# Last result stored by blocks, and the root of the third layer's norm applied to its units as they leave PSUM

**Profile.** One profiled execution on the slowest core, in us unless ns is written; L12 is line 12 of the kernel. 1 busy time (PEld: TensorE's weight loads), 2 busy tenths in 40 slices (PEclk: granted clock), 3 DMA queues, 4 the chain that ended last, 5 costly groups with the idle time before them and its releaser, 6 DMA issues. The chain is left out here.

```text
span 2568.1 us, 47717 instructions
## 1 busy us (share of the span) xinstructions
PE 2306.6 (90%) x17886; PEld 1915.2 (75%) x17886; DVE 1252.7 (49%) x1964; ACT 1105.8 (43%) x1868; POOL 743.6 (29%) x818
## 2 busy tenths in 40 slices
PE   7998999999759999999958769978899989999987
PEld 6956666666658999999947769968897566666657
DVE  4133555655343666666663236652311445655652
ACT  3065544544333555444443136662312644444431
POOL 2143322322221222222222314542111532322311
PEclk9998999999879999999958879988999999999998
DMA  4011433433221111111003011101112033433432
GB/s 151 17 44 36 118 111 103 119 99 112 99 75 75 52 52 44 52 52 52 27 11 124 8 58 38 54 2 60 66 41 83 27 98 99 121 97 107 120 126 94
DMA packets 103268, 187.59 MB, mean 73 GB/s; under 512 B 15610, under 2 KB 84220, under 8 KB 101780
## 3 DMA queue, kind: packets, MB, share of 16 engines
q1 hardware_dynamic: 103060, 184.81, 22.7%
HBM read 164.84 MB, written 19.92 MB: 72 GB/s over the span
## 5 line engine op out<-in xcount | busy, mean ns | idle before, releaser
L1328 POOL TENSOR_TENSOR latents_t_lo<-pages_t,latents_t_hi 128x256 fp32r<-128x256 f32 x256 | 187.1, 731 | 550.1 <-ACT latents_t_hi L1543 549.2
L1685 DVE TENSOR_REDUCE sums<-w_uq 128x8 f32<-128x512 f32 x256 | 175.1, 684 | 279.6 <-ACT w_uq L1551 279.1
L2004 PE MATMUL ps<-normed_hi,w_hi 128*128 128x344 f32 x768 | 260.9, 340 | 30.5 <-DMA g_norm<-in_hgrn_g_norm 27.2
L2004 PE MATMUL ps<-normed_hi,w_lo 128*128 128x344 f32 x768 | 251.5, 327 | 0.0
L2004 PE MATMUL ps<-normed_lo,w_hi 128*128 128x344 f32 x768 | 251.2, 327 | 0.0
L1406 PE MATMUL ps<-w_uk_hi,latents_t_hi 128*128 128x512 f32 x512 | 236.1, 461 | 10.3 <-POOL latents_t_lo L1328 10.3
L1551 ACT ACTIVATE w_uq<-ps 128x512 f32<-128x512 f32 x256 | 152.8, 597 | 213.6 <-PE ps L1406 212.6
L1406 PE MATMUL ps<-w_uk_hi,latents_t_lo 128*128 128x512 f32 x512 | 204.3, 399 | 0.0
L1406 PE MATMUL ps<-w_uk_lo,latents_t_hi 128*128 128x512 f32 x512 | 204.0, 398 | 0.0
L332 PE MATMUL ps<-src_hi,w_hi 128*128 128x344 f32 x576 | 126.0, 328 | 58.5 <-POOL w_lo L303 58.5
L2004 PEld LDWEIGHTS ps<-normed_hi,w_hi 128*128 128x128 f32 x768 | 149.7, 195 | 35.7 <-DMA g_norm<-in_hgrn_g_norm 27.8
(11 more groups left out here) (320 smaller groups left out, 5431.0 us busy)
## 6 DMA issues: line engine op xcount, KB each, us to landing
pages_t<-in_pages_t SPq DMA_DIRECT2D x256, 208.0 KB, 2.6
pages<-in_pages SPq DMA_DIRECT2D x256, 128.0 KB, 2.1
w_slots<-in_w_hgrn SPq DMA_DIRECT2D x32, 512.0 KB, 3.6
w_slots<-in_w_mla_in SPq DMA_DIRECT2D x18, 512.0 KB, 3.6
x_home<-residual SPq DMA_DIRECT2D x2, 4128.0 KB, 15.1
w_slots<-in_w_rg SPq DMA_DIRECT2D x16, 512.0 KB, 3.3
residual<-in_x SPq DMA_DIRECT2D x8, 516.0 KB, 8.2
residual<-in_x SPq DMA_DIRECT2D x1, 4128.0 KB, 13.7
```

The source lines that it names most:

```text
L1328: nc.gpsimd.tensor_tensor(lat_lo[:, g % DEPTH, :, :].rearrange("p k t -> p (k t)"), ring[:, g % RING, 0:KVL], lat_hi[:, g % DEPTH, :, :].r ...
L1685: nc.vector.tensor_reduce(ss[:, b % 2, p, :], sq[:, g % 2, :].rearrange("p (h d) -> p h d", h=H), AX.X, ALU.add).then_inc(ssum, 1)
L2004: mm = nc.tensor.matmul(bank[:, 0:TT], w[:, slot, kk, :], x[:, kk, cols], start=(kk == 0 and m == 0), stop=(kk == KD - 1 and m == 2))
```

**Timings so far.**

| what | value |
|---|---|
| median of 3 executions | 2567.84 us (2567.36 to 2569.38) |
| the profiled execution: its own time / its span | 2569.87 us / 2568.1 us |
| TensorE matmul busy | 2306.6 us (90% of the span) |
| VectorE / ScalarE / GpSimd busy | 1252.7 / 1105.8 / 743.6 us |
| 1545 to 1695 us (RG-LRU heads): TensorE busy, granted clock | all of it, 1.00 |
| same stretch, each 25 us: VectorE / ScalarE / GpSimd busy | 15.4 to 17.7 / 16.0 to 17.1 / 13.4 to 14.7 us |
| drains of units 1, 3, 4, 5 of one head begin (ScalarE) | 1592.77, 1600.34, 1604.11, 1607.89 us |
| TensorE's wait for `w_lo` within the first head, 1522.9 to 1526.8 us | 4.0 us |
| granted clock 1520 to 1524 / 1524 to 1527 / 1527 to 1530 / 1530 to 1534 us | 1.00 / 0.69 / 0.50 / 0.75 |
| 512 KB load of a weight slot, issue to landing (median) | 3.6 us |
| last VectorE instruction begins, takes | 2555.03, 1.23 us |

**Reference program.**

```python
def rmsnorm(x, g):
    return x * lax.rsqrt(mean(x * x, axis=-1, keepdims=True) + EPS) * g

for li in range(4):
    h = rmsnorm(x, norm_g[li])
    x = x + mixer[li](h)          # out-projection included

def rglru_layer(h, ...):          # li == 2
    xb, gate = split(h @ w_in, 2)
    y = conv_b + sum(xpad[:, j:j + s] * conv_w[j] for j in range(4))   # xpad: xb with its history
    r = sigmoid(y @ w_a + b_a);  i = sigmoid(y @ w_x + b_x)            # per head of 128 channels
    log_a = -8 * r * softplus(-lam);  a = exp(log_a)
    u = sqrt(-expm1(2 * log_a)) * (i * y)
    hs = associative_scan(a, u)
    return (hs * silu(gate)) @ w_out
```

**Patch.** Two independent edits. The last out-projection writes each block of `x` to DRAM as soon as it is drained, in its own stage, and the stage behind it is gone. In front of the RG-LRU layer `h` is no longer made: the layer's projections take `x` times the gain, and the root (kept in `h`'s last block) is multiplied in when a unit leaves PSUM. For that the drains move from ScalarE (copies) to VectorE (products), at new places in its order.

```diff
 class Norm:
     def root(self, act):
-        for k in range(self.BY_POOL):
+        for k in range(self.BY_POOL if self.scaled else 0):
             nc.scalar.activation(c.h[:, k, :], c.x[:, k, :], ACT.Copy, scale=c.gains[:, self.layer, k:k + 1]) \
     def scale_first(self, pool):
+        if not self.scaled:
+            return
     def scale_rest(self, dve):
+        if not self.scaled:
+            return
 def streamed_projection(...):          # sync engine
+            def store(m):
+                sp.wait_ge(drained, m + 1)
+                sp.dma_start(x_out[:, m, :], c.x[:, m, :]).then_inc(stored, 16)
+            if x_out is not None:
+                for m in range(2, blocks):
+                    sp.wait_ge(w_lo_done, m - 1)
+                    sp.dma_start(ws[:, m % 2, :, :], w[m]).then_inc(w_landed[m % 2], 16)
+                    if m >= 4:
+                        store(m - 4)
+                for m in range(blocks - 4, blocks):
+                    store(m)
+                sp.wait_ge(stored, 16 * blocks)
+                return
 def rglru_heads(...):                  # scalar engine: all drain_unit calls removed
             for kk in range(KD):
-                nc.scalar.activation(h_hi[:, kk, :], c.h[:, kk, :], ACT.Copy).then_inc(h_hi_done, 1)
+                nc.scalar.activation(h_hi[:, kk, :], c.x[:, kk, :], ACT.Copy,
+                                     scale=c.gains[:, layer, kk:kk + 1]).then_inc(h_hi_done, 1)
 def rglru_heads(...):                  # vector engine
+            def drain_unit(h, u, n):
+                ...
+                nc.vector.tensor_tensor((xb if kind == 0 else graw)[:, u, lo + t * TT:lo + (t + 1) * TT],
+                                        c.ps[:, n % 2, 0:TT], c.rstd[:, cols], ALU.mult).then_inc(unit_drained, 1)
             def head(h, u, following, after):
+                if following is not None:
+                    drain_unit(following, 1 - u, 0)
+                    drain_unit(following, 1 - u, 1)
                 dve.wait_ge(a2_done, h + 1)
                 ...
                 if following is not None:
+                    drain_unit(following, 1 - u, 2)
                     convolution(following, 1 - u)
+                    drain_unit(following, 1 - u, 3)
                 dve.wait_ge(u_done, h + 1)
                 ...
+                if following is not None:
+                    drain_unit(following, 1 - u, 4)
+                    drain_unit(following, 1 - u, 5)
...
+            for n in range(NU):
+                drain_unit(0, 0, n)
             dve.wait_ge(loads, 48)
             convolution(0, 0)
             heads(dve, head)
...
-def store_residual(c):
...
-            sp.dma_start(dram["o_x"], c.x[:, :, :]).then_inc(stored, 16)
-            sp.wait_ge(stored, 16)
```

More of the change, by code:

```diff
@@ L81, in __init__ @@
         self.ps = ctx.enter_context(nc.psum_tensor("ps", [P, 8, 512], F32))
+        self.rstd = self.h[:, KD - 1, :]
     def eps(self, rows=P):
@@ L146, with __init__ @@
     BY_POOL = 3
-    def __init__(self, c, st, layer):
-        self.c, self.layer = c, layer
+    def __init__(self, c, st, layer, scaled=True):
+        self.c, self.layer, self.scaled = c, layer, scaled
         self.sq = st.sb("squares", [P, 2, T])
         self.acc = st.sb("square_sums", [P, T])
-        self.rstd = st.sb("rstd", [P, T])
+        self.rstd = st.sb("rstd", [P, T])[:, :] if scaled else c.rstd
         self.squared = st.sem("squared")
@@ L194, in root @@
         act.wait_ge(self.summed, 1)
-        nc.scalar.activation(split_tiles(self.rstd[:, :]), c.ps[:, 0:NT, 0:TT], ACT.Ln,
+        nc.scalar.activation(split_tiles(self.rstd), c.ps[:, 0:NT, 0:TT], ACT.Ln,
                              scale=1.0 / D, bias=c.eps()).then_inc(self.logged, 1)
         act.wait_ge(self.logged, 1)
-        nc.scalar.activation(self.rstd[:, :], self.rstd[:, :], ACT.Exp, scale=-0.5).then_inc(self.rstd_ready, 1)
+        nc.scalar.activation(self.rstd, self.rstd, ACT.Exp, scale=-0.5).then_inc(self.rstd_ready, 1)
     def scale_first(self, pool):
+        if not self.scaled:
+            return
         pool.wait_ge(self.rstd_ready, 1)
@@ L203, in scale_first @@
         for k in range(self.BY_POOL):
-            self.c.nc.gpsimd.tensor_tensor(self.c.h[:, k, :], self.c.h[:, k, :], self.rstd[:, :], ALU.mult)
+            self.c.nc.gpsimd.tensor_tensor(self.c.h[:, k, :], self.c.h[:, k, :], self.rstd, ALU.mult)
     def scale_rest(self, dve):
         c = self.c
+        if not self.scaled:
+            return
         dve.wait_ge(self.rstd_ready, 1)
@@ L210, in scale_rest, with streamed_projection @@
             c.nc.vector.scalar_tensor_tensor(c.h[:, k, :], c.x[:, k, :], c.gains[:, self.layer, k:k + 1],
-                                             self.rstd[:, :], op0=ALU.mult, op1=ALU.mult)
-def streamed_projection(c, w, blocks, kt, src, drain, norm_layer=None, also_load=None, x_back=None, x_in=None):
+                                             self.rstd, op0=ALU.mult, op1=ALU.mult)
+def streamed_projection(c, w, blocks, kt, src, drain, norm_layer=None, also_load=None, x_back=None, x_in=None, scaled=True, x_out=None):
     nc = c.nc
@@ L235, in streamed_projection @@
         x_landed = [st.sem(f"x_landed{n}") for n in range(KD // 2)] if x_in is not None else []
-        norm = None if norm_layer is None else Norm(c, st, norm_layer)
+        stored = st.sem("stored")
+        norm = None if norm_layer is None else Norm(c, st, norm_layer, scaled)
         block = st.block()
@@ L379, in block_of, with output_projection @@
     return buf[:, bass.ds(m, 1), :].rearrange("p b (a t) -> p (b a) t", a=NT)
-def output_projection(c, w, kt, src, next_layer, x_back=None, x_in=None):
+def output_projection(c, w, kt, src, next_layer, x_back=None, x_in=None, scaled=True, x_out=None):
     streamed_projection(c, w, KD, kt, src, lambda m, psum: c.nc.vector.tensor_tensor(
-        block_of(c.x, m), psum, block_of(c.x, m), ALU.add), next_layer, x_back=x_back, x_in=x_in)
+        block_of(c.x, m), psum, block_of(c.x, m), ALU.add), next_layer, x_back=x_back, x_in=x_in, scaled=scaled,
+                        x_out=x_out)
 class Mla:
@@ L1772, in mla_layer @@
         mla_attention(c, m, j, x_home)
-        output_projection(c, c.dram["w_mla_out"][j], NG, m.gate, following(layer), m.x_back)
+        output_projection(c, c.dram["w_mla_out"][j], NG, m.gate, following(layer), m.x_back,
+                          x_out=c.dram["o_x"] if following(layer) is None else None)
 CHUNKS = SEQ // P
@@ L2422, in hgrn_layer @@
         hgrn_heads(c, out, lb, olb)
-        output_projection(c, c.dram["w_hgrn_out"], KD, out, following(layer), x_in=c.dram["x_home"])
+        output_projection(c, c.dram["w_hgrn_out"], KD, out, following(layer), x_in=c.dram["x_home"],
+                          scaled=False)
 CONV = 4
@@ L2481, in _, with rglru_heads @@
             step(nc.vector.tensor_scalar(p8[:, :], p[:, :], 8.0, None, op0=ALU.mult))
-def rglru_heads(c, out, m8, p8):
+def rglru_heads(c, layer, out, m8, p8):
     nc, dram = c.nc, c.dram
@@ L2615, in weight_hi @@
                 nc.scalar.activation(w_hi[:, kind, :, :], ws[:, kind, :, :], ACT.Copy).then_inc(w_hi_done, 1)
[L2617 to L2627, removed]
             def head(h, u, following, after):
@@ L2633, in head @@
                 nc.scalar.activation(graw[:, u, :], graw[:, u, :], ACT.Silu).then_inc(gs_done, 1)
-                if following is not None:
-                    drain_unit(following, 1 - u, 0)
                 act.wait_ge(loads, 48)
@@ L2646, in head @@
                   .then_inc(i_done, 1)
-                if following is not None:
-                    drain_unit(following, 1 - u, 1)
                 act.wait_ge(r_done, h + 1)
@@ L2652, in head @@
                 nc.scalar.activation(th[:, :], r[:, :], ACT.Tanh, scale=p8[:, bass.ds(h, 1)]).then_inc(th_done, 1)
-                if following is not None:
-                    drain_unit(following, 1 - u, 2)
                 act.wait_ge(a_done, h + 1)
                 nc.scalar.activation(a2[:, :], a[:, :], ACT.Square).then_inc(a2_done, 1)
-                if following is not None:
-                    drain_unit(following, 1 - u, 3)
                 if after is not None:
@@ L2662, in head @@
                 nc.scalar.activation(a2[:, :], a2[:, :], ACT.Sqrt).then_inc(root_done, 1)
-                if following is not None:
-                    drain_unit(following, 1 - u, 4)
-                    drain_unit(following, 1 - u, 5)
             for kk in range(KD):
-                nc.scalar.activation(h_hi[:, kk, :], c.h[:, kk, :], ACT.Copy).then_inc(h_hi_done, 1)
+                nc.scalar.activation(h_hi[:, kk, :], c.x[:, kk, :], ACT.Copy,
+                                     scale=c.gains[:, layer, kk:kk + 1]).then_inc(h_hi_done, 1)
                 if kk == 1:
@@ L2671, in _ @@
             weight_hi(0, 1)
-            act.wait_ge(zeroed, 1)
-            for n in range(NU):
```

(28 more changed lines are left out.)

**Outcome.** New time over old: 1.0051, so slower.

The changed kernel takes 2581.93 us (median of 5 executions, 2579.18 to 2583.66); the kernel before, 2568.84 us (now also of 5). The ratio is 1.0051, 95% interval 1.004 to 1.0063: slower by 0.5%, some 13 us. The profiled execution took 2579.18 us, its span is 2577.4 us.

The account below looks back on a forecast made before the run. It took TensorE to bound the recurrence's heads. Gains of about 23 us less about 21 us given back there made net -2 us, 2566 us, 8 times in 10 between 2553 and 2583.

Parts of the forecast that it names:

- the step from a pause to its price: Recurrence's heads: late starts of unit 5 counted at their own length, about 21 us given back over seven heads.
- The norm's scaling pass in front of the recurrence: Ahead of the real recurrence: VectorE's 12.50 us pass and about 1 us of ScalarE copies go, about 13.4 us gained.
- The last store: Behind the last projection: landing falls from 11.2 us to about 3.6 us for a last 516 KB block, some 7.8 us gained.
- The first head: Recurrence's first head: part of the 4.0 us low-weights wait goes, convolution now behind six drains; 1 to 2 us gained.
- Drain 3: Recurrence's heads: behind the convolution on VectorE, it starts unit 5 about 3.3 us late in six heads, 1 us in one.
- the fall of the clock: Recurrence's heads: each pause drops TensorE's clock, adding some 16 us; slower by over 0.2% had chance 0.33.
- its alternative of 2582 us: Whole kernel: strongest way to end slower, TensorE's clock dropping at each pause in the heads, some 16 us more.

**Why the prediction was right about most terms and wrong about the sum.**

The prediction was 2566 us, no change to speak of, with 2553 to 2583 as its range; the kernel took 2581.93 us against 2568.84, 0.5% slower. It is the step from a pause to its price that failed.

The main cause: in the recurrence's heads TensorE sums six units, 0 to 5, in two PSUM banks by turns, and a unit may start only when the unit before last has been drained, that is, read out of its bank. The drain of unit 3 was put behind the convolution on VectorE, and TensorE, which had been busy throughout, now waits for it ahead of unit 5 in each of seven heads, 21.8 us in all, six of these pauses being 3.1 to 3.7 us long. Behind each of the six it ran part of unit 5 at half clock (1.2 in place of 2.4 GHz), which cost another 10.1 us. With drains 3 and 4 moved into the convolution and nothing else altered, the waits fall to 2.2 us, the clock stays at 1.00 and the kernel takes 2552.27 us, about 29 us less by the ratios.

- The norm's scaling pass in front of the recurrence was said to give 13.4 us. It gave 13.6 us between the last squares and the first split. Right.
- The last store was said to give 7.8 us (the landing times of 11.2 and 3.6 us that it was taken from give 7.6). It gave 8.8 us, and with the store by blocks alone the kernel took 2560.75 us against 2569.05. Right in kind, 1 us small: the blocks of 516 KB landed 3.2 us after issue.
- The first head was said to gain 1 to 2 us, and lost 0.4 us: TensorE's 4.0 us wait for the low weights went, and a 4.0 us wait for the convolution, now behind all six drains, came in its place.
- Drain 3 was said to start unit 5 about 3.3 us late in six heads and 1 us late in the seventh, 21 us in all. It was 21.8 us, and the mechanism is the one that was named: two GpSimd instructions hold up the convolution. An 8-element VectorE product took 2.38 us beside GpSimd in place of 0.22, and ended at 1566.48 us where GpSimd's product ended at 1566.46. The Trainium skill says in "SBUF — State Buffer", section "SBUF: two separate sides", that the port pair that VectorE and GpSimd share is an exclusive lock and that the loser blocks in full. The traces agree. With the earlier of the two GpSimd instructions, the split of the low weights, moved behind drain 3 the pause before unit 5 fell to 1.1 to 1.8 us in the six heads (2570.07 us).
- These pauses were priced at their own length. That is the step that failed: the heads lost 12 us beyond the pauses, 10.1 us of it half clock in unit 5. The prediction did name the fall of the clock, at 16 us and a time of 2582 us, but as the way to be wrong and not as the likeliest case, although the one pause of like length in the kernel before (4.0 us, in the first head) had been followed by a granted clock of 0.50. With 24 matmuls in the pause whose sums nobody reads, which left unit 5 as late as it was, the clock stayed at 1.00 and the kernel took 2571.04 us: 11 us come back. The Trainium skill describes such a case in "TensorE: Matmul & The Clock Gate", section "HAM oscillation — how this bites in real kernels": a wait in every tile can throttle the clock again each time, so that each tile starts cold. The trace agrees, in six heads of seven: the half clock came at the start of unit 5 or within 1 us of it.

Added up, -13.6, -8.8, +0.4, +21.8 and +12 us make +11.8 us; the medians differ by 13.1 us. What the prediction's sum lacked is the 12.

That its alternative of 2582 us met the measured time to 0.1 us is partly luck. The 16 us in it were 4 too many, since the fall of the clock and what came with it cost 2 us for each of the six pauses and not the 2.6 us read from the one in the kernel before. Other errors made up for them: the remaining terms came out 1.8 us worse than said, the time it started from was 1 us low, and 1.3 us of the medians stand in no term.

**What to carry to other kernels.**

When TensorE bounds a stage, an instruction that frees one of its banks belongs in the order of its engine where the bank is due, not behind a long piece of work: the same change cost 0.5% with its drains at one place and gave 0.6% with two of them at another. Price a pause of TensorE from a pause of like length in the same trace, the clock behind it included, and count how often it will come back; one such pause gave 2.6 us here, and the six that followed cost 2 us each. Before moving an instruction away from a collision, look at what it will meet at its new place.

**What the runs showed of the hardware that was not expected.**

- In the changed kernel pauses of 3.12 us were already followed by half clock, in both cases where they were that short; the one of 0.97 us was not. With GpSimd's split of the low weights moved behind drain 3, there were thirteen pauses of 0.96 to 1.90 us, and the clock fell behind one, the longest.
- Extra matmuls whose sums nobody reads made the kernel faster by 0.44%, since they kept the clock up through a pause.
- The collision goes both ways: beside VectorE's scan, which was under way first, GpSimd's split of the low weights took 4.20 us in place of 2.4.
- VectorE's drains, with one operand in PSUM, were never stretched in the changed kernel: all 48 took 0.50 to 0.52 us; the one at 1548.25 ran while GpSimd worked from 1546.14 to 1550.91.
